# Second-layer queries in three passes of halves, with their split moved to the end of the first layer, and narrower keys in the near scores

### What does this kernel compute?

```python
for layer in range(2):
    h = rmsnorm(x, norm_pre[layer])
    y = hgrn2_mixer(h, ...) if layer == 0 else swa_sink_mixer(h, ...)
    x = x + rmsnorm(y, norm_post[layer])

# hgrn2_mixer: 8 heads of 128; chunks of 64 tokens, sub-blocks of 16
q_raw, f_raw, i_raw, gate = split(h @ w_in, 4)
scores = einsum('bhnisd,bhnicd->bhnisc', q_hat, k_hat)   # 16 queries of sub-block i, keys of the chunk
scores = where(causal, scores, 0.0)                      # key 0..query only
# (values, carried state, norm of each head, * silu(gate), @ w_out)

# swa_sink_mixer: 16 query heads and 2 key heads of 64
q, k, v, gate = split(h @ w_in, [1024, 1152, 1280])
p = softmax(q k / 8 - alibi, with a sink)
return (p v * silu(gate)) @ w_out
```

### What does the change do?

The queries' eight weight blocks are split like the others: all high halves by ScalarE (into `q_hi`, which takes the place of the normal `w_hi` and `w_lo`), low halves 0 to 3 by VectorE, 4 to 7 by GpSimd, in place of the raw block. The turned residual is no longer copied to `h1` and split later: ScalarE writes `h1_hi` and VectorE `h1_lo` straight from PSUM; `h1_own` writes the full values, which keys and values still need. As `q_hi` lies where `w_gate_late` and `w_out` are loaded, these loads wait for the queries. In the second layer two gate blocks and two output blocks change places in the order of the halves. The near scores of sub-block i take 16 (i + 1) keys, and `k_near` is no longer cleared. ScalarE keeps head 0's turned keys ahead of the gate logs of head 1. In the opening passes a wait stands only at the first product that needs it.

```diff
 def low_on_vector(n):
-    return n >= BLK_OUT_A or A_ORDER[n] != ("g", 0)
+    return n < BLK_Q + 4 if n >= BLK_OUT_A else A_ORDER[n] != ("g", 0)
...
+    q_hi = sb("q_hi", [P, 8, KB * P], F32R, offset=w_at)
...
# SyncE
             load_late(5, raw[:, 0:4])
+            sp.wait_ge(S.block_used, BLK_Q + 4)
             load_late(6, w_gate_late[:])
+            sp.wait_ge(S.block_used, BLK_K)
             load_late(7, w_out[:])
-            sp.wait_ge(S.block_used, BLK_Q + 4)
             load_late(8, w_q[:, 0:4])
...
# GpSimd
-            pool.memset(k_near[:], 0.0).then_inc(S.buffers_set, 1)
...
+            query_low(BLK_Q + 4)
+            query_low(BLK_Q + 5)
             pool.wait_ge(S.mixed_lo_ready, HEADS)
             pool.dma_start(bias[:], alibi).then_inc(S.tables_loaded, 16)
             pool.dma_start(gain_last[:], gain_last_row.partition_broadcast(P)).then_inc(S.tables_loaded, 16)
+            query_low(BLK_Q + 6)
+            query_low(BLK_Q + 7)
...
# TensorE: near scores
-                        pe.matmul(score_ps[rows, c + i * SUB:c + (i + 1) * SUB], k_near[:, i, n],
+                        keys = SUB * (i + 1)
+                        pe.matmul(score_ps[rows.start:rows.start + keys, c + i * SUB:c + (i + 1) * SUB],
+                                  k_near[:, i, n, 0:keys],
                                   q_near[:, n * CHUNK + i * SUB:n * CHUNK + (i + 1) * SUB], start=True, stop=True)
...
# TensorE: opening
-                pe.wait_ge(S.rows_lo if w_part else S.rows_hi, group_of(k) + 1)
-                pe.wait_ge(S.x_lo if v_part else S.x_hi, parts_of_x(k, half))
+                if n == 0 and not v_part and half == 0 and k == ROW_GROUPS[group_of(k)][0]:
+                    pe.wait_ge(S.rows_lo if w_part else S.rows_hi, group_of(k) + 1)
+                if n == 0 and not w_part and (half == 0 or k < HALVED_ROWS):
+                    pe.wait_ge(S.x_lo if v_part else S.x_hi, parts_of_x(k, half))
...
# TensorE: queries
                 for g in range(2):
                     n = BLK_Q + 2 * (k // 2) + g
-                    if k % 2 == 0 and g == 0:
-                        late_ready(n)
-                    last = pe.matmul(ps[:, 6 + g, :], h1[:, k, own], late_rows(n)[:, k % 2],
-                                     start=k == 0, stop=k == KB - 1)
+                    pe.wait_ge(*low_ready(n))
+                    last = three_pass(ps[:, 6 + g, :], (h1_hi[:, k], h1_lo[:, k]), part(late_parts(n), ALL, k % 2),
+                                      k == 0, k == KB - 1)
...
# ScalarE: head 0, and the end of the first layer
+            keys_by_token(0)
             gate_logs(1)
-            keys_by_token(0)
...
             high(BLK_OUT_A + 7)
+            query_high(BLK_Q)
+            query_high(BLK_Q + 1)
             keep_state(hd)
+            query_high(BLK_Q + 2)
+            query_high(BLK_Q + 3)
             square_output(hd)
+            query_high(BLK_Q + 4)
             output_rms(hd)
+            query_high(BLK_Q + 5)
             mixed_high(hd)
+            query_high(BLK_Q + 6)
...
             take_halo(1)
+            query_high(BLK_Q + 7)
...
-            for k in range(0, KB, 2):
-                act.wait_ge(S.x1_turned, k // 4 + 1)
-                a.activation(h1[:, k, own], x1_turn_ps(k), ACT.Copy, scale=col["pre_b"][:, k:k + 1])\
-                    .then_inc(S.h1_even, 1)
+            for k in range(KB):
+                act.wait_ge(S.x1_turned, k // 2 + 1)
+                a.activation(h1_hi[:, k], x1_turn_ps(k), ACT.Copy, scale=col["pre_b"][:, k:k + 1])\
+                    .then_inc(S.h1_hi_ready, 1)
...
# ScalarE: second layer (after the queries are kept)
-            late_high_part(BLK_G + 6)
-            late_high_part(BLK_G + 7)
             act.wait_ge(S.q_rms_ready, 1)
             for g in range(2):
                 act.wait_ge(S.block_used, BLK_K - 1 + g)
                 a.activation(q_tok[:, g * HALF:(g + 1) * HALF], ps[:, 6 + g, :], ACT.Copy, scale=q_rms[:])\
                     .then_inc(S.qb_ready, 1)
+            late_high_part(BLK_G + 4)
+            late_high_part(BLK_G + 5)
             act.wait_ge(S.halo_mean, 2)
             inverse_rms(x1_norm[:, 0:CHUNK], halo_x1_mean_ps, 1.0 / D, S.rms_logged, S.halo_rms_ready, 5)
-            for i in range(4):
-                late_high_part(BLK_OUT_B + i)
+            late_high_part(BLK_G + 6)
+            late_high_part(BLK_G + 7)
+            late_high_part(BLK_OUT_B)
+            late_high_part(BLK_OUT_B + 1)
...
                     .then_inc(S.q_dim_ready, 1)
+            late_high_part(BLK_OUT_B + 2)
+            late_high_part(BLK_OUT_B + 3)
...
# VectorE
             low(BLK_OUT_A + 7)
+            query_low(BLK_Q)
+            query_low(BLK_Q + 1)
+            query_low(BLK_Q + 2)
             norm_and_gate(hd)
             mixed_low(hd)
+            query_low(BLK_Q + 3)
...
-            h1_by_dim(1)
-            h1_by_dim(3)
-            h1_by_dim(5)
-            h1_by_dim(7)
+            for k in range(KB):
+                h1_low(k)
...
# VectorE: second layer (before the first bias, and between the two halves of the heads)
-            for i in range(4):
-                late_low_part(BLK_OUT_B + i)
+            for n in (BLK_G + 6, BLK_G + 7, BLK_OUT_B, BLK_OUT_B + 1):
+                late_low_part(n)
...
                 if pair == 0:
-                    late_low_part(BLK_OUT_B + 4)
-                    late_low_part(BLK_OUT_B + 5)
+                    for i in range(2, 6):
+                        late_low_part(BLK_OUT_B + i)
```

More of the change, by code:

```diff
@@ L79, in low_on_vector @@
 def low_on_vector(n):
-    return n >= BLK_OUT_A or A_ORDER[n] != ("g", 0)
-DVE_BLOCKS = [n for n in range(EARLY_BLOCKS, BLK_Q) if low_on_vector(n)]
-POOL_BLOCKS = [n for n in range(EARLY_BLOCKS, BLK_Q) if not low_on_vector(n)]
+    return n < BLK_Q + 4 if n >= BLK_OUT_A else A_ORDER[n] != ("g", 0)
+DVE_BLOCKS = [n for n in range(EARLY_BLOCKS, BLK_K) if low_on_vector(n)]
+POOL_BLOCKS = [n for n in range(EARLY_BLOCKS, BLK_K) if not low_on_vector(n)]
 Z_B = 0
@@ L243, in x1_turn_ps @@
     def x1_turn_ps(k):
-        return ps[:, (4, 5, 0, 1)[k // 4 * 2 + k % 2], k % 4 // 2 * P:(k % 4 // 2 + 1) * P]
+        return ps[:, (4, 5, 0, 1)[k // 2], k % 2 * P:(k % 2 + 1) * P]
     def value_ps(qd):
@@ L272, in build @@
         o_done o_squared o_mean o_logged o_rms_ready o_scaled mixed_ready mixed_hi_ready mixed_lo_ready
-        y_own y_squared y_summed y_gained_ready y_rms_ready x1_ready x1_turned h1_even h1_odd h1_hi_ready h1_lo_ready halo_h1_ready
+        y_own y_squared y_summed y_gained_ready y_rms_ready x1_ready x1_turned h1_hi_ready h1_lo_ready h1_own_ready halo_h1_ready
         x1_squared own_rms_ready q_rms_ready diag_ready own_norm own_norm_kept
@@ L314, in late_high @@
     def late_high(n):
+        if n < BLK_K:
+            return q_hi[:, n - BLK_Q]
         if n < BLK_OUT_B:
@@ L321, in late_low @@
     def late_low(n):
+        if n < BLK_K:
+            return late_r[n - BLK_Q][:]
         if n < BLK_G + 4:
@@ L457, in low, with query_low @@
                 pool.tensor_tensor(lo, raw[:, n % RAW_SLOTS], hi.bitcast(F32), ALU.subtract).then_inc(S.w_lo_pool, 1)
-            for n in POOL_BLOCKS:
-                low(n)
+            def query_low(n):
+                pool.wait_ge(S.w_hi_ready, n - EARLY_BLOCKS + 1)
+                pool.tensor_tensor(late_low(n), late_blocks(n), late_high(n).bitcast(F32), ALU.subtract)\
+                    .then_inc(S.w_lo_pool, 1)
+            low(BLK["g", 0])
             pool.wait_ge(S.x_lo, parts_of_x(KB - 1, 0))
@@ L545, in local_scores @@
                     pe.wait_ge(S.rstd_ready, 1)
-                    pe.wait_ge(S.buffers_set, 3)
                 else:
@@ L748, in turn_x1 @@
                     last = pe.transpose(x1_turn_ps(k), x1_tok[:, k * P:(k + 1) * P], ident[:])
-                last.then_inc(S.x1_turned, 1)
+                    if k % 2:
+                        last.then_inc(S.x1_turned, 1)
             def late_ready(n):
@@ L757, in queries_by_token @@
             def queries_by_token(k):
[L758 to L761, removed]
+                pe.wait_ge(S.h1_lo_ready, k + 1)
                 if k == 0:
@@ L798, in _ @@
                     pe.wait_ge(S.halo_h1_ready, 1)
+                    pe.wait_ge(S.h1_own_ready, 2)
                     late_ready(BLK_K)
@@ L812, in gates_by_token @@
                     n = BLK_G + 4 * g + i
-                    if n == BLK_G:
-                        pe.wait_ge(S.h1_lo_ready, 1)
                     late_split(n)
@@ L1062, in silu_sigmoid, with query_high @@
                 a.activation(qg_sig[:], qg_sig[:], ACT.Exp).then_inc(S.qg_sig_ready, 1)
+            def query_high(n):
+                act.wait_ge(late_loaded[max(i for i, first in enumerate(LATE_GROUPS) if first <= n)], 16)
+                if n == BLK_Q:
+                    act.wait_ge(S.block_used, BLK_OUT_A + SPLIT_SLOTS)
```

(42 more changed lines are left out.)

### Where does the old version spend its time?

One profiled execution on the slowest core, in us unless ns is written; L12 is line 12 of the kernel. 1 busy time (PEld: TensorE's weight loads), 2 busy tenths in 40 slices (PEclk: granted clock), 3 DMA queues, 4 the chain that ended last, 5 costly groups with the idle time before them and its releaser, 6 DMA issues.

```text
span 362.5 us, 6427 instructions; the slowest of 8 cores (361.9 to 362.5 us)
## 1 busy us (share of the span) xinstructions
PE 351.2 (97%) x2054; PEld 290.3 (80%) x2054; DVE 253.6 (70%) x484; ACT 203.2 (56%) x322; POOL 9.3 (3%) x17
## 2 busy tenths in 40 slices
PE   8999999899999999999999999999999989999993
PEld 8777788788898888888888988898787865587672
DVE  2588699878695795577658557877459646887553
ACT  3677567638526725462654348364365348766742
POOL 2100130000000000000000000000000010000000
PEclk9999999999999999999999999999999999999999
DMA  6997173301311310132123013223307999940001
GB/s 130 308 303 261 59 177 143 118 9 52 116 61 59 118 58 2 58 116 61 57 63 113 3 59 118 58 59 116 117 3 211 323 317 348 336 149 2 2 0 58
DMA packets 13455, 42.74 MB, mean 118 GB/s; under 512 B 1280, under 2 KB 3216, under 8 KB 13296
## 3 DMA queue, kind: packets, MB, share of 16 engines
q1 hardware_dynamic: 12672, 39.35, 34.2%
q0 software_dynamic: 752, 2.99, 2.8%
HBM read 41.81 MB, written 0.52 MB: 117 GB/s over the span
## 4 chain that ended last, share of the span: by engine, by line
PE 87%; DVE 6%; issue 4%; ACT 2%; DVEq 1%; POOL 0%; ACTq 0%; POOLq 0%
PE ps L477 15%; PE ps L479 14%; PE ps L478 14%; PE ps L584 9%; PE ps L501 6%; PE ps L534 4%; PE ps L769 4%; PE ps L502 3%; PE ps L552 2%; PE ps L577 2%; PE ps L524 1%; PE ps L805 1%; PE ps L488 1%; PE ps L562 1%; PE ps L857 1%
## 5 line engine op out<-in xcount | busy, mean ns | idle before, releaser
L477 PE MATMUL ps<-h,w_hi 128*128 128x512 f32 x208 | 83.3, 400 | 0.0
L479 PE MATMUL ps<-h,w_lo 128*128 128x512 f32 x208 | 81.2, 390 | 0.0
L478 PE MATMUL ps<-h,w_hi 128*128 128x512 f32 x208 | 81.0, 390 | 0.0
L479 PEld LDWEIGHTS ps<-h,w_lo 128*128 128x128 f32 x208 | 39.0, 188 | 8.4
L477 PEld LDWEIGHTS ps<-h,w_hi 128*128 128x128 f32 x208 | 39.1, 188 | 7.7
L478 PEld LDWEIGHTS ps<-h,w_hi 128*128 128x128 f32 x208 | 39.1, 188 | 7.3
L1287 DVE TENSOR_TENSOR w_lo<-raw,w_hi 128x1024 fp32r<-128x1024 f32 x32 | 38.5, 1220 | 3.0 <-ACT w_hi L943 2.8
L501 PE MATMUL ps<-h,w_hi 128*128 128x384 f32 x128 | 38.7, 369 | 0.2 <-issue 0.2
L943 ACT CAST w_hi<-raw 128x1024 fp32r<-128x1024 f32 x33 | 34.2, 1041 | 1.2 <-PE ps L479 1.2
L502 PE MATMUL ps<-h,w_lo 128*128 128x192 f32 x128 | 32.1, 251 | 0.0
L584 PE MATMUL ps<-h,w_hi 128*128 128x512 f32 x96 | 24.8, 400 | 0.0
(11 more groups left out here) (261 smaller groups left out, 658.6 us busy)
## 6 DMA issues: line engine op xcount, KB each, us to landing
raw<-weights SPq DMA_DIRECT2D x37, 512.0 KB, 4.2
w_q<-weights SPq DMA_DIRECT2D x4, 1024.0 KB, 11.5
x_raw<-x_t SPq DMA_DIRECT2D x6, 512.0 KB, 11.1
raw<-weights SPq DMA_DIRECT2D x1, 2048.0 KB, 11.8
w_gate_late<-weights SPq DMA_DIRECT2D x1, 2048.0 KB, 21.5
w_out<-weights SPq DMA_DIRECT2D x1, 2048.0 KB, 28.0
w_q<-weights SPq DMA_DIRECT2D x1, 2048.0 KB, 14.5
raw<-weights SPq DMA_DIRECT2D x3, 384.0 KB, 10.1
```

The costliest lines, as they stand in the source:

```text
L477: pe.matmul(dst, w[0], v[0], start=start, stop=False)
L478: pe.matmul(dst, w[0], v[1], start=False, stop=False)
L479: return pe.matmul(dst, w[1], v[0], start=False, stop=stop)
```

### How long did it take before?

| | |
|---|---|
| median of 3 runs | 365.23 us (365.0 to 365.26) |
| the profiled execution | 364.07 us |
| its span, slowest core | 362.5 us |
| all cores' spans | 361.9 to 362.5 us |
| granted TensorE clock | 0.996 to 0.999 |
| TensorE busy | 351.2 us, 97% |
| VectorE, ScalarE busy | 253.6 us (70%), 203.2 us (56%) |
| GpSimd busy | 9.3 us, 3% |
| TensorE's share of the chain that ended last | 87% |
| DMA | 42.74 MB, mean 118 GB/s |

### What was expected?

The prediction took TensorE, busy 97% of the span, to bound the kernel. Gains of 0.4 (queries), 1.3 (near scores), 0.8 (first head) and 0.5 us (opening) summed to 3.0 us, so 362.2 us, between 360.5 and 364.4.

### Did it help?

Change in run time: +3.4%.

The changed kernel takes 378.53 us (median of 6 runs, 376.18 to 397.97) beside 365.23 us before (6 runs). The ratio is 1.0339, 95% interval 1.0302 to 1.0376: about 12.4 us slower. The medians take in runs in which one die was slow at a lower clock, and the ratios leave them out; so a ratio here is not exactly the quotient of two medians.

A forecast was written before the change was run, and what follows sets the result against it.

The forecast's parts named there:

- Queries in three passes, 2.8 us less on TensorE: Query products on TensorE: sixteen take 11.0 us as three passes of halves instead of 13.8 us, 2.8 us less.
- Near scores, 1.3 us gained: Near-score records on TensorE: mean key width falls from 64 to 40, some 7 ns off each of 192, 1.3 us.
- Extra halves ready in time: Before the first query products: eight extra splits, about 1.2 us each on VectorE, four on GpSimd, fit into pauses.
- Late loads: Gate and output weights landing late hold up ScalarE; with GpSimd slowing VectorE some 4 us lost, 366.6 us; slower 0.07.
- Two more low halves ahead of the second half's bias, 2.4 us: VectorE between the logits' halves: four low halves, 4.7 us for 2.36, leave 0.4 us of the queries' gain.
- First head 0.8 us and opening 0.5 us: TensorE's 1.0 us wait for head 0's turned keys shrinks, 0.8 us; opening passes with most waits gone return 0.5 us.

### Why was the prediction wrong?

The forecast was 362.2 us, faster; the kernel became 3.4% slower, about 12.4 us. The main cause is that the change, for a gain of 2.9 us in the queries, put new costs on the chain, of which the forecast saw one at its size. In the two profiled spans (362.5 and 374.7 us) they are: 5.0 us between the queries' end and the first logits, from weights that now load late; 3.7 us in the near scores; 3.7 us from GpSimd's halves colliding with VectorE; 2.3 us from two more low halves ahead of the second half's softmax; and 0.9 us at the end, where the granted clock was lower (0.77 from 350 to 357.5 us, where the answering stretch before had 1.00). Less 2.9 us for the queries and 0.6 us for head 0 and the opening, that is 12.1 of the 12.2 us. With the first four undone together, and only the three-pass queries and small items left, the ratio to the kernel before was 0.9948 (0.9923 to 0.9973) in place of 1.0339. These sizes are of the two slowest cores; over all eight cores the collision cost 2.7 to 3.7 us and the late weights 3.1 to 4.9.

**Queries in three passes, 2.8 us less on TensorE: right.** From the first query product to the keys, 14.2 us became 11.4.

**Near scores, 1.3 us gained: wrong in sign.** The step that failed is that a record's time is a fixed part plus a part for its key columns, so fewer columns can only help. Where all products of a head had one width, that was so (0.54 us a head at 16 keys, 1.09 at 64). But the change alternates widths, and each passage between at most 32 columns and more costs about 0.155 us. With five in a head, 1.09 us became 1.55, over eight heads 3.7 us; with 64 keys in all of them again the 24 records took 1.09 us and the kernel 373.6 us. The Trainium skill, TensorEngine Tiling (Array Packing), Key Properties, says that a change of tiling mode drains the engine. The Trainium skill, same page, Available Configurations, lists column sizes of 128, 64 and 32. The runs agree, as 16 with 32 and 48 with 64 changed at no visible cost, and 32 to 48 or 64 to 16 did not. The traces name no mode: the cost of each passage is shown, a drain as its reason is not.

**Extra halves ready in time: true of when they were finished, wrong about their neighbours.** The prediction had the eight new halves, four of them on GpSimd, ready before the queries, at no cost to others. It took GpSimd as free because it was idle. Its two subtractions ran beside the last head's gate and split, and VectorE's two instructions there took 1.29 and 1.82 us in place of 0.42 and 0.29. TensorE waited 2.5 us and then ran passes of 0.43 us in place of 0.23, about 1.2 us more until the output's last product. With GpSimd's halves moved behind that place, both instructions were short again, but the residual's update took 8.55 us in place of 1.41 and the kernel 384.81 us. With all halves on VectorE the kernel took 373.88 us, and 3.7 us came back ahead of the queries. The Trainium skill, SBUF — State Buffer, Who interferes with whom, says that a VectorE instruction with two SBUF inputs contends with a GpSimd instruction that reads SBUF, and that their shared port pair is an exclusive lock. Here each of the slowed instructions has both inputs in SBUF, while VectorE's product with one input in PSUM kept its 0.68 us beside GpSimd.

**Late loads: left out of the sum; named only as the likeliest way to end slower (366.6 us), and too small there.** That sentence gave late weights and GpSimd's slowing of VectorE some 4 us together; they measured 5.0 and 3.7. The high halves of the queries lie where the gate and output weights go, so the gates' load was issued at 314.1 us instead of 288.7 and took 12.0 us for 2 MB. ScalarE waited 5.4 us and VectorE, behind it, 7.0 us. Each serves its work in order, and the scaled keys and turned queries, which need none of those weights, stood behind them. With these weights loaded by pairs of blocks, each pair as soon as its place was free, the kernel took 370.8 us and brought the logits 4.7 us nearer to the queries.

**Two more low halves ahead of the second half's bias, 2.4 us: right in mechanism and size.** It measured 2.3 us. No run undid this alone. With it undone beside the other three, the time from the first logits to the end was 35.6 us on four cores (35.2 to 35.6 before, 37.4 to 39.8 after) and up to 37.9 on the others. The forecast let it cancel the queries' gain, but since the first logits came 9 us late and not 2.8 us early, it was added to the loss.

**First head 0.8 us and opening 0.5 us: too large.** Head 1's near scores began 0.1 us earlier although head 0's had taken 0.46 us more, so both together gave some 0.6 us between these two cores. Over the eight cores the mean start is 0.3 us later, so both gave 0.2 us. TensorE's 1.0 us wait for the kept keys went, a wait of 0.6 us for the kept values came, and the opening ran into a wait of 1.2 us for VectorE's sum of squares.

What stays open: near scores at 64 keys, all halves on VectorE and loading by pairs, each alone, gave back 4.9, 4.0 and 6.9 us, 15.8 us in all, where all four costs undone together gave 14.3. Their intervals are up to 1% wide on either side, so the split between them rests on the traces. The low clock was not varied by itself.

### What carries over to other kernels?

Keep neighbouring small products on one side of 32 columns: group them by width or pad them. Before work goes to an idle engine, list what the other engine on its port does at that time, two SBUF inputs above all, and lay a new buffer only where no later load is waiting. Every engine serves its list in order, so a split whose weights come late goes behind whatever does not need them.

### What did the hardware show that was not expected?

Five changes of column size in 24 records cost as much as the records themselves: 0.79 us of products took 1.55. A record on the same side of 32 columns as the last one starts 24 to 80 ns after it, one on the other side 106 to 140 ns after.

A VectorE instruction that meets a run of GpSimd instructions back to back can wait for the whole run, not only for the one in progress. With GpSimd's four halves moved behind the last head, they took 2.33 to 2.41 us each from 298.91 to 308.2, and the first of VectorE's two updates, which started at 300.87, took 7.89 us, the second 0.74. It isn't always so: in the changed kernel GpSimd's two halves ended at 296.94 and 299.37, and VectorE's two instructions, of 0.42 and 0.29 us when alone, ended at 297.15 and 299.52, each some 0.2 us after one half's end. What decides between the two is not shown.

A pause of 2.5 us on TensorE was followed by six passes at 0.43 us each, the level of 1.2 GHz; in the kernel before, without that pause, the same passes took 0.23 us. With all four costs undone, the two cores whose clock fell to 0.92 after the first logits were the two that set the kernel's time.
